# Separate 8 KB places for raw weight tiles and their high parts, and a retention output product in plain fp32

## The chip, the cores and the metric

One Trainium2 chip, eight of its cores. Every core computes the output of its own 128 tokens (of 1024). The metric is the device time of one launch in microseconds, that of the slowest core.

## The reference

One encoder layer over x of 1 x 1024 x 1024 in float32:

```
x = x + 0.5 * swiglu(rmsnorm(x), ffn1)             # over all 1024 tokens
q_r,k_r,v_r,g_r, q_a,k_a,v_a, gate_r,gate_a = rmsnorm(x) @ w_in
A = groupnorm(retention(q_r,k_r,v_r)) * silu(g_r) @ w_ret_out     # 512 -> 1024
B = window_attention(q_a,k_a,v_a, |n-m| <= 128)   @ w_att_out     # 512 -> 1024
x = x + (sigmoid(gate_r)*A + sigmoid(gate_a)*B) @ w_out
x = x + 0.5 * swiglu(rmsnorm(x), ffn2)             # 1024 -> 2 x 2752 -> 1024
y = rmsnorm(x)
```

## The kernel before

Each core computes the first feed-forward layer for all tokens (the first 650 us or so, not touched here), and after it everything else for its own 128 tokens, except the keys and values, which it projects for all eight chunks of tokens.

Everything after the first feed-forward layer reads its weights as 60 tiles, numbered in the order of `TILES`: a tile is 128 partitions x 2048 float32 (1 MB; `f_rest.0` and `f_rest.1` are 128x1536). Tile 0 is kv_a, 1 and 2 q_a, 3 to 6 k and v, 7 to 12 gate0 to gate2, 13 and 14 q, 15 and 16 g, 17 and 18 att, 19 and 20 gate3, 21 and 22 ret (w_ret_out), 23 to 26 mix (w_out), 27 to 59 the second feed-forward layer: tiles of `f_gate{g}`, `f_up{g}` and `f_out{g}` for blocks g of 512 hidden columns, then `f_rest.0`, `f_rest.1`, `f_out4.0`, `f_out4.1`, `f_out5.0`.

Products are made at near float32 precision from operands in a rounded format (fp32r). A tile's life has four steps. SyncE's queue loads it (`load_tile`). ScalarE copies the raw tile into a rounded high part (`tile_high`, line 1281). VectorE subtracts the high part from the raw tile (`tile_low`, line 1771) and writes the low part over the raw tile, in the same place. TensorE makes each product of three matmuls, left high x right high, left high x right low, left low x right high (`three`, line 933). The left operand (128 tokens) is split the same way: `y_hi` and `y_lo` for the retention branch, `m_hi` and `m_lo` for the merged branches, `x2_hi`, `x2_lo` and `h_hi`, `h_lo` in the second feed-forward layer.

The places: `slot_plan` gives each tile one of nine slots. A slot is a pair of 8 KB (per partition) places, one for the high part, one for the raw tile that becomes the low part. Six slots are contiguous; three (from slot 6 on) are chunk slots: column ranges of the arrays of the first stage, which open once those columns are read for the last time (after v4, v6 and gate3); their rows in memory are of 1 KB each. A tile gets the slot that opens first, and a slot opens again, both halves at once, when TensorE has ended the last group that reads its tile. `group_done` counts TensorE's groups in the order of `GROUPS`, and `ended(name)` is the count after a group. All loads stand in one queue in tile order, each behind a wait on `group_done`.

The order of work on each engine is written out by hand. TensorE, from the end of the attention part on: y, att0, att1, gate3.0, turn_y (transpose of the gated retention output), gate3, ret0, ret1, turn_m0 (transpose of half of the merged branches), mix with tiles 23 and 24 for half 0, turn_m1, mix with tiles 23 and 24 for half 1, mix0, mix1.2, turn_x0, mix1, then f_gate0.0, turn_x1 and the rest of block 0, and for g = 1 to 4: f_gate(g), turn_h(g-1), f_up(g), f_out(g-1). It ends with turn_h4 (before f_rest), f_rest, f_out4.0, turn_h5, half of f_out4.1, last0, f_out4, last1. The transposes are lines 951, 1210 and 1211. VectorE, from gated attention on: gate_attention(0), gate_attention(1), merge(0), tile_low(23), low_merged(0), merge(1), tile_low(24), tile_low(25), low_merged(1), tile_low(26), tile_low(27). In block g of the feed-forward layer ScalarE has tile_high of f_out(g-1).0, silu_hidden(g), high_hidden(g-1), tile_high of f_out(g-1).1, and four more tile_highs; VectorE has the matching tile_lows, low_hidden(g-1) and gate_hidden(g) (lines 2339 and 2332).

## Time and profile before

| | us |
|---|---|
| runs of the kernel before | 973.08, 973.89, 1014.32; median 973.89 |
| the profiled execution | 977.06 |
| its span, slowest core (core 1) | 975.3 |
| spans of the other cores | 963.6 to 973.7 |
| TensorE busy, core 1 | 929.7 (95%) |
| VectorE / ScalarE / GpSimd busy | 670.6 / 455.5 / 336.4 |

Times in the profile count from the first instruction of a core. The span lacks 1.8 us of the execution's time. A busy time says how long an engine had an instruction in it, not that the end waited for it.

### The profile page before, as it was taken

The page shows a single profiled execution, that of the slowest core. Times are in us where ns is not written, and L with a number is a line of the kernel's source. Part 1 is how long each engine was busy: PE and PEld are TensorE (multiplying, and loading weights), DVE is VectorE, ACT ScalarE, POOL GpSimd, SP SyncE. Part 2 cuts the span into 40 slices and gives each one's busy share as a digit, 9 for nine tenths or more (in the row PEclk, how much of TensorE's full clock was granted, in tenths as well). Part 3 has the DMA queues.
Part 4 walks back from the last instruction along what each step waited for, and adds up shares of the span by engine and source line. Part 5 has one row for each costly group of instructions (what it writes and reads, how often), then busy time and mean ns, then how long its engine had stood idle before and what let it go on. Part 6 is the DMA issues. An engine that isn't in the chain of part 4 may idle for free.

```text
span 975.3 us, 10807 instructions; the slowest of 8 cores (963.6 to 975.3 us)
## 1 busy us (share of the span) xinstructions
PE 929.7 (95%) x4137; PEld 754.6 (77%) x4137; DVE 670.6 (69%) x744; ACT 455.5 (47%) x519; POOL 336.4 (34%) x243
## 2 busy tenths in 40 slices
PE   5899999999999999998999999999999999899996
PEld 3687788888888888886778888878777878778864
DVE  4996775666657666657766767478664446889775
ACT  6552333332333333235555646355524333867664
POOL 3122543434344435456679678840000000000000
PEclk9799999999999999999999999999999999999999
DMA  8026324223322424449863565215503537799993
GB/s 240 22 66 162 115 73 136 98 87 119 119 87 97 134 71 123 147 134 268 246 195 106 175 195 140 65 56 200 179 1 132 164 103 232 235 320 327 323 309 108
DMA packets 66611, 148.96 MB, mean 153 GB/s; under 512 B 5248, under 2 KB 29184, under 8 KB 60672
## 3 DMA queue, kind: packets, MB, share of 16 engines
q1 hardware_dynamic: 54240, 135.86, 44.9%
q10 hardware_dynamic: 12320, 12.42, 4.5%
q8 instruction: 33, 0.54, 0.2%
q14 instruction: 18, 0.15, 0.0%
HBM read 127.54 MB, written 20.71 MB: 152 GB/s over the span
## 4 chain that ended last, share of the span: by engine, by line
PE 69%; DMA 9%; DVE 5%; ACT 3%; POOL 2%; issue 1%; SPq 0%; ACTq 0%; DVEq 0%
PE ps L776 47%; PE ps L933 19%; DMA wt_raw<-w 4%; DVE wt_lo L1771 2%; DMA b_lo<-wout 2%; POOL lo L2461 2%; DMA a_lo<-b_spill 2%; PE ps L1000 1%; ACT wt_hi L1281 1%; DMA t_lo<-b_spill 1%; DMA st_b<-win 1%; PE ps L951 1%; ACT hi L1375 1%; DVE x L1927 1%; PE ps L1008 1%
## 5 line engine op out<-in xcount | busy, mean ns | idle before, releaser
L1771 DVE TENSOR_TENSOR wt_lo<-wt_raw,wt_hi 128x2048 fp32r<-128x2048 f32 (+1 forms) x48 | 108.1, 2265 | 37.2 <-ACT wt_hi L1281 37.2
L1927 DVE SCALAR_TENSOR_TENSOR x<-ps,x 128x512 f32<-128x512 f32 x140 | 94.4, 687 | 54.0 <-PE ps L776 51.8
L1281 ACT ACTIVATE wt_hi<-wt_raw 128x2048 fp32r<-128x2048 f32 (+1 forms) x48 | 90.0, 1894 | 29.0 <-DMA wt_raw<-w 28.9
L2400 POOL TENSOR_TENSOR gb<-gb,rstd 128x512 f32<-128x512 f32 x21 | 44.9, 2138 | 160.3 <-DVE gb L1847 141.0
L933 PE MATMUL ps<-wt_hi,a_hi 128*128 128x512 f32 (+1 forms) x200 | 78.1, 391 | 2.0 <-ACT x_tok L1591 1.3
L933 PE MATMUL ps<-wt_lo,a_hi 128*128 128x512 f32 (+1 forms) x200 | 76.1, 381 | 0.0
L933 PE MATMUL ps<-wt_hi,a_lo 128*128 128x512 f32 (+1 forms) x200 | 76.0, 380 | 0.0
L776 PE MATMUL ps<-t_hi,hi 128*128 128x512 f32 x176 | 69.3, 394 | 4.5 <-DVE x L1927 3.9
L776 PE MATMUL ps<-t_hi,hi_b 128*128 128x512 f32 x168 | 65.6, 391 | 3.2 <-DVE gb L1847 3.1
L776 PE MATMUL ps<-t_lo,hi 128*128 128x512 f32 x176 | 68.5, 389 | 0.0
L776 PE MATMUL ps<-t_hi,lo 128*128 128x512 f32 x176 | 68.5, 389 | 0.0
L776 PE MATMUL ps<-t_hi,hi_a 128*128 128x512 f32 x168 | 66.0, 393 | 1.4 <-ACT diff L1338 1.4
L776 PE MATMUL ps<-t_lo,hi_a 128*128 128x512 f32 x168 | 65.8, 392 | 0.0
L776 PE MATMUL ps<-t_hi,lo_a 128*128 128x512 f32 x168 | 65.8, 392 | 0.0
L776 PE MATMUL ps<-t_hi,lo_b 128*128 128x512 f32 x168 | 65.4, 389 | 0.0
L776 PE MATMUL ps<-t_lo,hi_b 128*128 128x512 f32 x168 | 65.4, 389 | 0.0
L2520 POOL TENSOR_TENSOR g_tok<-g_tok,gn_gain 128x512 f32<-128x512 f32 x1 | 1.4, 1393 | 184.1 <-ACT g_tok L1672 184.1
L776 PE MATMUL ps<-a_hi,hi_a 128*128 128x512 f32 x160 | 62.2, 389 | 0.0
L776 PE MATMUL ps<-a_lo,hi_a 128*128 128x512 f32 x160 | 62.2, 389 | 0.0
L776 PE MATMUL ps<-a_hi,lo_a 128*128 128x512 f32 x160 | 62.2, 389 | 0.0
L1819 DVE TENSOR_TENSOR lo_b<-st_b,hi_b 128x1024 fp32r<-128x1024 f32 (+1 forms) x42 | 60.6, 1484 | 0.0
L776 PE MATMUL ps<-a_hi,hi 128*128 128x512 f32 x132 | 51.7, 392 | 3.6 <-POOL lo L2461 2.1
(383 smaller groups left out, 2364.9 us busy)
## 6 DMA issues: line engine op xcount, KB each, us to landing
wt_raw<-w SPq DMA_DIRECT2D x46, 1024.0 KB, 10.4
st_a<-win SPq DMA_DIRECT2D x21, 512.0 KB, 4.2
st_b<-win SPq DMA_DIRECT2D x21, 512.0 KB, 4.8
b_spill<-diff SPq DMA_DIRECT2D x41, 256.0 KB, 4.6
t_lo<-b_spill SPq DMA_DIRECT2D x20, 512.0 KB, 10.2
b_spill<-rawv SPq DMA_DIRECT2D x33, 256.0 KB, 5.0
x<-xT SPq DMA_DIRECT2D x16, 512.0 KB, 9.5
low_plain<-w SPq DMA_DIRECT2D x8, 1024.0 KB, 8.5
```

Of the source, the lines that this page charges most:

```text
L776: mm = pe.matmul(ps[:, bank, :], w(n), mv, start=opens and n == 0 and part == 0, stop=n == len(ks) - 1 and part == 2, skip_group_check=True)
L933: mm = pe.matmul(to, left[a], right[b][rows], start=first and part == 0, stop=last and part == 2, **kw)
L951: mm = pe.transpose(ps[:, bank, P * j:P * j + P], src(j), ident)
L1000: mm = pe.matmul(ps[:, h // 2, at_col:at_col + 2 * P], k_tok[:, P * h:P * h + P], flat(v_far[:, h, :, :]), start=c == 1 and h % 2 == 0, st ...
L1008: mm = pe.matmul(ps[:, 2 + a, 0:3 * P], qa_t[rows, a, :], ka_t[rows, :], start=True, stop=True)
L1281: act.activation(whole(wt_hi, t), whole(wt_raw, t), ACT.Copy).then_inc(tile_hi, 1)
L1375: h = act.activation(hi2[b][:, lo:hi, k0:k1, :], src[g], ACT.Copy)
L1771: dve.tensor_tensor(whole(wt_lo, t), whole(wt_raw, t), f32(whole(wt_hi, t)), ALU.subtract).then_inc(tile_lo, 1)
L1819: dve.tensor_tensor(slots1(lo_a, lo_b, lo, hi), staged(lo, hi), f32(slots1(hi_a, hi_b, lo, hi)), ALU.subtract).then_inc(lo1, 1)
L1927: dve.scalar_tensor_tensor(out=x[:, m, part], in0=ps[:, bank, :], scalar=0.5, in1=x[:, m, part], op0=ALU.mult, op1=ALU.add).then_inc(xacc, 1)
L2400: pool.tensor_tensor(gb[:, R], gb[:, R], rstd[:, R], ALU.mult).then_inc(g2_scaled, 1)
L2461: low = pool.tensor_tensor(lo2[b][:, lo:hi, k0:k1, :], src[g], f32(hi2[b][:, lo:hi, k0:k1, :]), ALU.subtract)
```

## The change

Places are given singly. There are twelve contiguous 8 KB units and eight chunk units of 1 KB rows (five of the columns of the chunk slots before, which open after v2, v4, v6, v6 and gate3, and three of columns that come free after turn_m1, mix1 and turn_x1). `unit_plan` gives each tile a raw unit (which becomes its low part) and, apart from it, a high unit. The load waits for the raw unit alone; `tile_high` waits for the load and then for the high unit. The high units in use after the key and value tiles are 4, 5, 13, 2 and 6, five of them; all others serve raw tiles.

The product with w_ret_out (tiles 21 and 22) is made of plain float32 matmuls, one for each 128x512 piece, out of the raw tile (`whole_product`, `retained`). Its left operand is one float32 copy `y_t`. These two tiles have no tile_high, no tile_low and no high unit, and TensorE waits for their load instead. The loads of gain2 and gain_out stand four and five tiles later in the queue.

```diff
@@ -100,6 +100,14 @@
 GROUPS = [part for step in GROUPS for part in ([step + ".0"] * (step in HALVED) + [step])]
 
 
+WHOLE = [t for t, name in enumerate(TILES) if name.partition(".")[0] in ("ret",)]
+
+
+def splits_before(t):
+
...
+SOLID_UNITS = 12
+CHUNK_UNITS = ("v2", "v4", "v6", "v6", "gate3", "turn_m1", "mix1", "turn_x1")
+ONCE = SOLID_UNITS + 2
+FIRST_PLACES = ((1, 0), (8, 4), (9, 5), (3, 2), (10, 6), (11, 7))
+RAW_UNITS = (1, 8, 9, 12, 14, 15, 16, 17, 18, 19)
+HIGH_UNITS = (0, 4, 5, 13)
+KEY_TILES = [TILE_AT[name] for name in ("k.0", "k.1", "v.0", "v.1")]
+KEY_HIGHS_KEPT = 2
+
+
+def unit_plan():
+
+    def soonest(pool, t):
+        flat_only = TILES[t].startswith("f_rest")
+        at, u = min(f for f in pool if f[1] < SOLID_UNITS or not flat_only)
+        pool.remove((at, u))
+        return at, u
+
+    opens = [0] * SOLID_UNITS + [ended(name) for name in CHUNK_UNITS]
+    raws = [(opens[u], u) for u in RAW_UNITS]
+    highs = [(opens[u], u) for u in HIGH_UNITS]
+    uses, plan = [0] * len(opens), []
     for t in range(len(TILES)):
 
-        at, s = min(f for f in free if f[1] < SOLID_SLOTS or not TILES[t].startswith("f_rest"))
-        free.remove((at, s))
-        uses[s] += 1
-        plan.append((s, at, uses[s]))
-        if s != ONCE:
-            free.append((last_use(t), s))
+        if t in WHOLE:
+            (raw_at, raw), high_at, high = soonest(raws, t), 0, None
+        elif t < len(FIRST_PLACES):
+            (raw, high), raw_at, high_at = FIRST_PLACES[t], 0, 0
+            raws = [f for f in raws if f[1] != raw]
+            highs = [f for f in highs if f[1] != high]
         else:
-            assert last_use(t) <= ended("gate3")
+            (raw_at, raw), (high_at, high) = soonest(raws, t), soonest(highs, t)
+        uses[raw] += 1
+        plan.append((raw, raw_at, uses[raw], high, high_at))
+        done = last_use(t)
+        assert ONCE not in (raw, high) or done <= ended("gate3")
+        if raw != ONCE:
+            raws.append((done, raw))
+        if high not in (None, ONCE):
+            kept = t not in KEY_TILES or KEY_TILES.index(t) < KEY_HIGHS_KEPT
+            (highs if kept else raws).append((done, high))
     return plan
 
 
-PLAN = slot_plan()
+PLAN = unit_plan()
 
...
+        unit_at = [AT_W + 8 * KB * n for n in range(4)] + [AT_BHI + 8 * KB * t for t in range(4)]
+        unit_at += [AT_BLO + 8 * KB * t for t in range(4)]
+        wt_part = [at(f"wt_part{u}", [P, 4 * HALF], F32R, offset=a) for u, a in enumerate(unit_at)]
+        wt_raw = [at(f"wt_raw{u}", [P, 4 * HALF], F32, offset=a) for u, a in enumerate(unit_at)]
...
-        wt_hi += [chunks(low_cols, 1), chunks(high_cols, 5), chunks(low_cols, 5)]
-        wt_lo += [chunks(low_cols, 3), chunks(low_cols, 5), chunks(high_cols, 0)]
-        wt_raw += [chunks(low_plain, 3), chunks(low_plain, 5), chunks(high_plain, 0)]
+        chunk_at = ((low_cols, low_plain, 1), (low_cols, low_plain, 3), (high_cols, high_plain, 5), (low_cols, low_plain, 5),
+                    (high_cols, high_plain, 0), (high_cols, high_plain, 2), (high_cols, high_plain, 4), (high_cols, high_plain, 6))
+        wt_part += [chunks(rounded, c) for rounded, _, c in chunk_at]
+        wt_raw += [chunks(plain, c) for _, plain, c in chunk_at]
...
-        y_hi, y_lo = (chunks(low_cols, 7, 1)[:, k:k + RH, :] for k in (0, RH))
+        y_t = chunks(low_plain, 7, 1)[:, 0:RH, :]
...
             def load_tile(t):
-                s, free_after, use = PLAN[t]
+                u, free_after = PLAN[t][:2]
                 need(sp, group_done, free_after)
                 src = w2[t, :, 0:width(t)]
-                if s >= SOLID_SLOTS:
+                if u >= SOLID_UNITS:
                     src = src.rearrange("p (k n) -> p k n", k=KT)
-                sp.dma_start(whole(wt_raw, t), src).then_inc(tile_loaded[s], 16)
+                sp.dma_start(raw_of(t), src).then_inc(tile_loaded[u], 16)
...
-                if TILES[t] == "mix.3":
+                if TILES[t] == "f_up0.1":
                     sp.wait_ge(group_done, ended("gate3"))
                     sp.dma_start(gain2, norm_rows[0, :, :].rearrange("p (k n) -> p k n", k=KT)).then_inc(gain2_loaded, 16)
-                elif TILES[t] == "f_gate1.1":
+                elif TILES[t] == "f_gate2.1":
                     sp.wait_ge(group_done, ended("ret1"))
                     sp.dma_start(flat(gain_out[:, :, :]), norm_rows[1, :, :]).then_inc(gain_out_loaded, 16)
...
             def wait_tile(t):
 
-                pe.wait_ge(tile_lo, t + 1)
+                if t in WHOLE:
+                    pe.wait_ge(tile_loaded[PLAN[t][0]], 16 * PLAN[t][2])
+                else:
+                    pe.wait_ge(tile_lo, splits_before(t) + 1)
 
             def three(to, left, t, start, n, first, last, **kw):
 
-                right = (columns(wt_hi, t, start, n), columns(wt_lo, t, start, n))
-                if PLAN[t][0] >= SOLID_SLOTS:
-                    to = two(to)
+                units = (PLAN[t][3], PLAN[t][0])
                 for part, (a, b) in enumerate(((0, 0), (0, 1), (1, 0))):
                     rows = slice(0, left[a].shape[0])
-                    mm = pe.matmul(to, left[a], right[b][rows], start=first and part == 0, stop=last and part == 2, **kw)
+                    mm = pe.matmul(to if units[b] < SOLID_UNITS else two(to), left[a], columns(units[b], start, n)[rows],
+                                   start=first and part == 0, stop=last and part == 2, **kw)
                 return mm
+
+            def whole_product(to, left, t, start, n, first, last):
+
+                u = PLAN[t][0]
+                moved = wt_raw[u][:, start:start + n] if u < SOLID_UNITS else \
+                    wt_raw[u][:, start // (2 * P):(start + n) // (2 * P), :]
+                return pe.matmul(to if u < SOLID_UNITS else two(to), left, moved, start=first, stop=last)
...
+            def retained(bank, i):
+                for j in range(2):
+                    t = TILE_AT[f"ret.{j}"]
+                    wait_tile(t)
+                    for kk in range(2):
+                        k = 2 * j + kk
+                        mm = whole_product(ps[:, bank, :], y_t[:, k, :], t, D * kk + HALF * i, HALF, k == 0, k == RH - 1)
+                    half_done(f"ret{i}", j, mm)
+                return mm
...
-            pe.wait_ge(low_done, parts_of("y"))
+            pe.wait_ge(copied, copy_of("y"))
             pe.wait_ge(g_silu, 1)
             begin("ret0")
-            branch(6, "ret", (y_hi, y_lo), 0).then_inc(group_done, 1)
+            retained(6, 0).then_inc(group_done, 1)
             pe.wait_ge(sig_done, 4)
-            mm = branch(7, "ret", (y_hi, y_lo), 1)
+            mm = retained(7, 1)
             begin("ret1")
             mm.then_inc(group_done, 1)
...
             def tile_high(t):
-                s, _, use = PLAN[t]
-                act.wait_ge(tile_loaded[s], 16 * use)
-                act.activation(whole(wt_hi, t), whole(wt_raw, t), ACT.Copy).then_inc(tile_hi, 1)
+                u, _, use, h, high_free = PLAN[t]
+                act.wait_ge(tile_loaded[u], 16 * use)
+                need(act, group_done, high_free)
+                high, raw_tile = high_of(t), raw_of(t)
+                act.activation(like(high, raw_tile), like(raw_tile, high), ACT.Copy).then_inc(tile_hi, 1)
...
-            tile_high(21)
-            tile_high(22)
             act.wait_ge(group_done, ended("turn_y"))
-            act.activation(y_hi, heads(ps[:, 3, :]), ACT.Copy).then_inc(high_done, 1)
+            act.activation(y_t, heads(ps[:, 3, :]), ACT.Copy).then_inc(copied, 1)
             sigmoid(3)
...
             def tile_low(t):
 
-                dve.wait_ge(tile_hi, t + 1)
-                dve.tensor_tensor(whole(wt_lo, t), whole(wt_raw, t), f32(whole(wt_hi, t)), ALU.subtract).then_inc(tile_lo, 1)
+                dve.wait_ge(tile_hi, splits_before(t) + 1)
+                high, raw_tile = high_of(t), raw_of(t)
+                dve.tensor_tensor(like(low_of(t), high), like(raw_tile, high), f32(like(high, raw_tile)), ALU.subtract
+                                  ).then_inc(tile_lo, 1)
...
-            tile_low(21)
-            dve.wait_ge(high_done, parts_of("y"))
-            dve.tensor_tensor(y_lo, heads(ps[:, 3, :]), f32(y_hi), ALU.subtract).then_inc(low_done, 1)
-            tile_low(22)
             gate_attention(0)
             gate_attention(1)
```

## Rows read from the trace of the kernel before

**Rows 1.** Spans and mean granted clock of two cores.

```profile
core 1: 975.3 us, clock 0.989
core 2: 973.7 us, clock 0.991
```

**Rows 2.** The page's slices (40 equal parts of the span): DMA engines' busy tenths.

```profile
DMA  8026324223322424449863565215503537799993
```

**Rows 3.** Chain that ended last, last 60 us, core 1 (start, length, what).

```profile
917.38 16.80 DMA wt_raw<-w
...
938.59 6.02 PE ps L933 x24
...
945.13 13.80 DMA wt_raw<-w
...
964.33 5.04 PE ps L933 x18
```

**Rows 4.** The same chain, 838 to 876 us.

```profile
842.64 2.29 DVE wt_lo L1771
...
844.98 4.38 PE ps L933 x18
...
852.47 2.21 DVE low_cols L1771
...
854.73 2.21 PE ps L933 x6
...
872.37 2.21 DVE wt_lo L1771
```

**Rows 5.** Busy time by stretch, core 1: length, PE, PEld, DVE, ACT, POOL, PEclk, DMA share, GB/s.

```profile
802.00:808.00 6.00, 6.00 (x30) 4.96 (x29) 4.38 (x12) 3.16 (x3) 0.00 (x0) 1.00 0.01 3
808.00:811.00 3.00, 3.00 (x19) 2.60 (x18) 3.00 (x3) 2.23 (x2) 0.00 (x0) 1.00 0.22 38
828.00:850.00 22.00, 21.09 (x107) 17.05 (x105) 17.95 (x17) 17.25 (x17) 1.39 (x1) 1.00 0.72 232
```

**Rows 6.** DMA packets by size, core 1, 885 to 895 us, then 925 to 932 us.

```profile
DMA packets 1095, 3.25 MB, mean 325 GB/s; under 512 B 48, under 2 KB 791, under 8 KB 791
```

```profile
DMA packets 374, 2.23 MB, mean 319 GB/s; under 512 B 34, under 2 KB 112, under 8 KB 112
```

**Rows 7.** Transposes of the hidden blocks on core 1: turn_h1, turn_h2, turn_h5.

```profile
902.51 0.27 PE L951 MATMUL ps<-ident,h_tok 128*128 128x128 f32 x1
...
919.33 0.60 PE L951 MATMUL ps<-ident,h_tok 128*128 128x128 f32 x4
...
961.74 0.33 PE L1210 MATMUL ps<-ident,h_tok 128*128 128x128 f32 x1
```

**Rows 8.** Core 2: turn_h2, and the end of its chain.

```profile
920.58 0.38 PE L951 MATMUL ps<-ident,h_tok 128*128 128x128 f32 x2
```

```profile
962.79 5.04 PE ps L933 x18
...
967.85 0.70 DVE x L2377
```

**Rows 9.** Chain, core 1: fp32 matmuls (L1008, L1081, L1000) beside split ones (L933).

```profile
739.51 5.45 PE ps L933 x24
744.96 2.77 PE ps L1008 x8
...
785.49 3.63 PE ps L1081 x12
...
824.18 1.74 PE ps L1000 x8
```

**Rows 10.** Groups of 870 to 960 us, core 1: busy us, mean ns, idle before and releaser.

```profile
L1771 DVE TENSOR_TENSOR wt_lo<-wt_raw,wt_hi 128x2048 fp32r<-128x2048 f32 x21 | 47.7, 2288 | 10.2 <-ACT wt_hi L1281 10.2
```

```profile
L1281 ACT ACTIVATE wt_hi<-wt_raw 128x2048 fp32r<-128x2048 f32 x21 | 39.9, 1915 | 17.5 <-DMA wt_raw<-w 17.4
```

**Rows 11.** The DMA queue's own waits from 800 us on: total us, times, longest.

```profile
SPq L693 <- PE ps L933: 116.7, 32, 12.7
```

More of the change, by code:

```diff
@@ L100 @@
 GROUPS = [part for step in GROUPS for part in ([step + ".0"] * (step in HALVED) + [step])]
+WHOLE = [t for t, name in enumerate(TILES) if name.partition(".")[0] in ("ret",)]
+def splits_before(t):
+    return t - sum(w < t for w in WHOLE)
 def ended(name):
@@ L126, in last_use @@
     return ended(f"{name}.{part}" if f"{name}.{part}" in GROUPS else name)
-SOLID_SLOTS = 6
-CHUNK_SLOTS = ("v4", "v6", "gate3")
-ONCE = SOLID_SLOTS + 1
-def slot_plan():
-    free = [(0, s) for s in range(SOLID_SLOTS)] + [(ended(name), SOLID_SLOTS + n) for n, name in enumerate(CHUNK_SLOTS)]
-    uses, plan = [0] * len(free), []
-    for t in range(len(TILES)):
-        at, s = min(f for f in free if f[1] < SOLID_SLOTS or not TILES[t].startswith("f_rest"))
-        free.remove((at, s))
-        uses[s] += 1
-        plan.append((s, at, uses[s]))
-        if s != ONCE:
-            free.append((last_use(t), s))
-        else:
-            assert last_use(t) <= ended("gate3")
+SOLID_UNITS = 12
[16 more added lines that the diff above has]
+    uses, plan = [0] * len(opens), []
+    for t in range(len(TILES)):
+        if t in WHOLE:
[4 more added lines that the diff above has]
+            highs = [f for f in highs if f[1] != high]
+        else:
+            (raw_at, raw), (high_at, high) = soonest(raws, t), soonest(highs, t)
[8 more added lines that the diff above has]
+            (highs if kept else raws).append((done, high))
     return plan
-PLAN = slot_plan()
+PLAN = unit_plan()
 KB = 1024
@@ L368, in block_program @@
         group_done = sem("group_done")
-        tile_loaded = [sem(f"tile_loaded{s}") for s in range(len(wt_hi))]
+        tile_loaded = [sem(f"tile_loaded{s}") for s in range(len(wt_raw))]
         tile_hi, tile_lo = sem("tile_hi"), sem("tile_lo")
@@ L416, in width, with whole, raw_of, low_of @@
             return 8 * REST if TILES[t].startswith("f_rest") else 4 * HALF
-        def whole(slots, t):
-            s = PLAN[t][0]
-            return slots[s][:, 0:width(t)] if s < SOLID_SLOTS else slots[s]
-        def columns(slots, t, start, n):
-            s = PLAN[t][0]
-            return slots[s][:, start:start + n] if s < SOLID_SLOTS else slots[s][:, start // (2 * P):(start + n) // (2 * P), :]
+        def whole(places, u, t):
+            return places[u][:, 0:width(t)] if u < SOLID_UNITS else places[u]
+        def raw_of(t):
+            return whole(wt_raw, PLAN[t][0], t)
+        def low_of(t):
+            return whole(wt_part, PLAN[t][0], t)
+        def high_of(t):
+            return whole(wt_part, PLAN[t][3], t)
+        def like(a, b):
+            if len(a.shape) >= len(b.shape):
+                return a
+            return a.rearrange("p (k n) -> p k n", k=KT)
+        def columns(u, start, n):
+            if u < SOLID_UNITS:
+                return wt_part[u][:, start:start + n]
+            return wt_part[u][:, start // (2 * P):(start + n) // (2 * P), :]
         ROPED = ["k0", "ka0", "ka1", "ka2", "qa"] + [f"k{c}" for c in range(1, 6)] + ["q", "k6", "k7"]
@@ L436, in halves @@
             return a.rearrange("p (g f d) -> p g f d", g=g, f=2)
-        COPIES = ["ka", "qa", "k", "q", "states"]
-        SPLIT = ["att", "y", "m0", "m1", "x0", "x1"] + [f"h{g}" for g in range(FG + 1)]
+        COPIES = ["ka", "qa", "k", "q", "states", "y"]
+        SPLIT = ["att", "m0", "m1", "x0", "x1"] + [f"h{g}" for g in range(FG + 1)]
         def copy_of(name):
```

6 lines of the change are left out of this document (removed).

## The prediction

> **What bounds the kernel now.** I read the spans of all cores first. The slowest core, core 1, ends at 975.3 us, core 2 at 973.7 [rows 1]: any of them can set the time after a change, so each step below is done for both. The page's slices show where the memory traffic lies: DMA engines at nine tenths or more in slices 36 to 39 (853 to 951 us), and slack before them [rows 2]. The chain of waits says what that does. In its last 60 us there are two long DMA pieces, loads of weight tiles issued at 917.38 and 945.13 that took 16.80 and 13.80 us, with TensorE idle at the end of each [rows 3]. The queue's own waits tell why loads aren't issued sooner: 116.7 us, in 32 waits, on TensorE's groups, which is the wait for a slot [rows 11]. ScalarE waits 17.4 us for tiles to land between 870 and 960 us, VectorE in turn 10.2 us for ScalarE [rows 10].
>
> How much of that reaches TensorE is seen by the transposes of the hidden blocks. From turn_h1 (902.51) to turn_h2 (919.33) core 1 takes 16.82 us, and that holds 72 matmuls of 512 columns; at 5.45 us for 24 [rows 9] these need 16.4 us, and the transposes the rest. So up to 919 us TensorE runs without a gap, although loads are already late for ScalarE. Behind it, to turn_h5 (961.74) it takes 42.4 us [rows 7]. Without waits it would take 16.8 (the same pattern to turn_h3), 11.3 (48 matmuls, 10.9, and a transpose, 0.35) and 7.2 (f_rest, 24 matmuls of 384 columns, 4.1 by the same rate; 12 matmuls, 2.7; a transpose): 35.3 us. The gap is 7.1 us. Behind turn_h5 come 0.2 for the transpose, 6 matmuls of 1.4 us and the last 18 in 5.04 us [rows 3]: 6.6 us, while it takes 7.6 now. The stretch from 842 to 875 us has another bound: VectorE's written order. The chain goes through tile_lows which end at 844.9, 854.7 and 874.6, each with TensorE behind it [rows 4].
>
> **The change, part by part.**
>
> *Retention product.* 24 split matmuls (5.45 us by [rows 9]) go, 8 plain float32 ones of 512 columns come. Four of 256 columns took 1.74 us, two instructions each (L1000), so one of 512 costs 0.87 and eight 6.9 us. The bounds: four of 384 columns and 64 rows took 2.77 us (L1008), 0.92 for 512 columns, 7.4 in all; six of 512 columns, but with 64 output rows, took 3.63 us (L1081), 4.8 for eight, another shape and thus the far end. So this term lies between -0.6 and +2.0 us; I take +1.5, as L1000 has the same full shape. Against it stands the wait for tile 22's low part: VectorE's subtraction ends at 844.9, TensorE starts behind it at 844.98 [rows 4], some 0.7 us of idle time, and the change removes it, with two tile_lows (2.29 each), two tile_highs (1.9 each) and `y_lo`. The copy `y_t` stands where `y_hi` stood, and its cover is the second half of gate3 (2.7 us). Together: ret1 ends 0.8 us later at most, I take 0.6. The removed VectorE work buys nothing more: what is late next is turn_m0, then `m_hi`, `m_lo`, merge(1) and tile_low(24) (ends 854.7 [rows 4]), and all of these start from the end of ret1. So that whole row moves with it, and the 2 us gap of TensorE at 852 to 854 stays, as does the one at 874.6. The start of the feed-forward block moves by +0.6 us.
>
> A rule of the notes speaks to this term. The Trainium skill, FP8 and Floating Point Precision, TensorE Precision Notes, has true FP32 as four passes through the array, which against three split products would make 5.45 into 7.3 us, 0.4 more than I take. The trace's 1.74 us for 1024 columns is nearer to 6.9.
>
> *Loads.* I ran both plans. Tiles 24 to 29 wait now for g, att1.0, gate3.0, gate3, gate3, ret1.0; after the change for v7, v7, g.0, g, att1.0, gate3.0. At gate3 three more tiles are issued, at mix1 five, in the feed-forward block six. This helps only if the engines have idle time there. They have: from 808 to 811 us they are 0.22 busy (tile 19 now waits for k7.0, then for v6), from 828 to 850 us 0.72 busy [rows 5]. That is 2.3 plus 6.2, 8.5 us of full-rate traffic. 802 to 808 us stays idle, since no place opens there. The last load, issued at 945.13 and landed at 958.93 [rows 3], then lands near 950. Core 1 needs its two parts for last0 at about 956.8 (919.33 + 0.6 + 35.3 + 1.6), thus its landing by 952.6 (1.9 us for tile_high and 2.3 for tile_low [rows 10]). The margin is 2.6 us, and greater for the tiles before it. So the loads' gaps go altogether, and TensorE is late next.
>
> More of the tiles lie in chunk units: of tiles 24 to 59 fifteen, where nine did. Rows of 1 KB might load slower. In 885 to 895 us 791 of 1095 packets were small, in 925 to 932 us 112 of 374, and the rates were 325 and 319 GB/s [rows 6]: at full load no difference. The Trainium skill, Perfetto Trace Analysis, What "DMA-bound" means, says that large descriptors are what matter in such a stretch. By that rule each further chunk tile would cost some time and eat of the 2.6 us; the rows don't show it.
>
> *High units.* Five of them. tile_high of tile t now waits until TensorE has ended tile t-5, which leaves four tiles, 10.9 us, for tile_high (1.9), tile_low (2.3) and whatever is queued before them. The tightest is f_out(g-1).1: its tile_high stands behind silu_hidden(g) and high_hidden(g-1), some 1.3 us after f_gate(g) ends. Its low part is due 8.5 us after that end and ready after 5.5. Queued behind a waiting tile_high on ScalarE are the same two, and TensorE's turn_h and VectorE's gate_hidden depend on them. I find every such wait over before what it could hold back. Cost nothing, cover 3 us.
>
> *gain2* is issued at about the same time (it waits for gate3), but behind some eight tiles' traffic; by the 3.2 us for 1 MB of [rows 6] it lands near 853 and is read at 864. Nothing.
>
> **The sum.** Last matmul on core 1: 919.33 + 0.6 + 35.3 + 6.6 = 961.8, now 969.4. On core 2: 920.58 + 0.6 + 41.9 = 963.1, now 967.85 [rows 8]. Core 2 becomes the slowest. Its tail from there to the end of the span is 5.9 us: 969.0, and with 0.3 for what may remain at turn_h5, 969.3. That is 6.0 us less than 975.3. The profiled execution of 977.06 becomes 971.1. The median of the runs is 973.9, which is 3.2 below the profiled one; less 6.0 that is 967.9.
>
> **The rivals.**
>
> *The head start is smaller than counted.* If traffic to all cores in 828 to 850 us runs slower than in later stretches, or the queue holds the loads, a few us of the waits before turn_h4 and last0 stay. Half of the 8.5 us lost leaves 1.6 us of lateness at the end, more in the middle: 3 us gained in place of 6, 971. For it: eight cores load at once. Against it: the rates of [rows 6] were reached while all eight loaded.
>
> *The places don't do what they are for.* If the traffic is bound throughout by something that the plan doesn't move, the last landing stays at 958.9, the end behind it too, and the product's price is hidden under that wait. Time 974. Against it is the idle share of [rows 5].
>
> *High units become the bound, and it gets slower.* The place is f_out(g-1).1 and the four tiles behind it. The cover is 3 us. From more than that on, one subtraction more in VectorE's queue (2.29 us) before each group's tile, TensorE waits once in each of five blocks: +11.5, of which the -6.0 is to be taken: 979.4. VectorE would have 6 subtractions, one low_hidden and one gate_hidden, 15.2 us in each 16.8, so it is near. Against it: from turn_h1 to turn_h2 VectorE did all of this already without holding TensorE up.
>
> *Core 2 gains as core 1 does.* If the waits in front of turn_h2 on core 2 (it is 1.2 us behind core 1) go too, and the product costs nothing, 965.
>
> **How the numbers follow.** Forecast (966.5 to 969.5) 0.50, smaller head start 0.18, no effect 0.08, high units 0.08, greater gain 0.16. The measurement can tell about 2% (19.5 us) from no change; neither the forecast nor any rival reaches that, so within 2% has 0.96, and I leave 0.02 to each side for what I don't see. The range takes in the greater gain and the two small ones with the bounds of the float32 price: 963.5 to 974.5.
>
> **What would show it.** In the profile after: DMA share near 1.0 from 811 us on and falling off about 950; eight float32 matmuls pieces from 843 to 850 us, turn_m0 0.6 us later; turn_h2 to turn_h5 in 35.3 us on every core; ScalarE no longer waiting for DMA but for TensorE in tile_high; core 2 or its like slowest, all cores closer together. I would be wrong if TensorE has gaps before 919 us that name a tile_high or tile_low, if the last landing isn't before 953 us, or if the granted clock stands at 1.2 GHz for many microseconds behind the gap at 852 us.

## Result, and the profile after

The median of eight executions is 989.4 us, where 967.9 was forecast, in 963.5 to 974.5. For the kernel before, the median of eight is 1004.9, above the 973.9 us that the prediction started from: in five of the eight executions of each kernel some cores ran at a lower granted clock, and the others took 967.1, 967.8 and 969.9 us after, and 973.1, 973.9 and 976.3 before. By these the kernel after takes 0.9932 of the time of before, 95% interval 0.9907 to 0.9958: 0.7% less, where 6.0 of 977.06 us, 0.6%, was forecast. In the profiled execution of after cores 6 and 7 end at 980.9 and 985.0 us with a granted clock of 0.96 and aren't used here. The other six end at 956.6 to 964.2 us, among them:

```profile
core 0: 959.0 us, clock 0.991
core 1: 964.2 us, clock 0.996
core 2: 963.1 us, clock 0.990
```

Core 1 ends 11.1 us sooner than in [rows 1]. Not all of that is the change's. The first stage, up to the transposes that begin the last part (turn_y), differs from one execution to the next on every core; core 1's turn_y came at 839.6 us before and at 836.5 after. So what follows is counted from turn_y to the end of the span. It was 131.3 to 135.6 us before, mean 133.8, and is 126.7 to 128.3 on the six cores after, mean 127.5.

Busy time by stretch on core 1 after, the same columns as [rows 5]:

```profile
808.00:811.00 3.00, 3.00 (x15) 2.47 (x14) 3.00 (x4) 0.00 (x0) 0.00 (x0) 1.00 1.05 339
828.00:850.00 22.00, 20.43 (x80) 13.72 (x78) 12.95 (x17) 13.24 (x14) 1.09 (x1) 1.00 1.00 329
880.00:910.00 30.00, 30.00 (x137) 24.81 (x136) 28.09 (x17) 23.10 (x16) 0.00 (x0) 1.00 1.01 319
910.00:940.00 30.00, 30.00 (x138) 24.82 (x137) 25.26 (x15) 20.07 (x14) 0.00 (x0) 1.00 0.99 307
```

The DMA engines' idle share of [rows 5] is filled: 1.05 and 1.00 of full load where it was 0.22 and 0.72. TensorE is busy for the whole of 910 to 940 us. But look at the last column. At a share of 1.00 the engines moved 322 GB/s before, in both of the last two stretches:

```profile
880.00:910.00 30.00, 30.00 (x137) 24.82 (x137) 26.50 (x16) 22.02 (x15) 0.00 (x0) 1.00 1.01 322
910.00:940.00 30.00, 28.88 (x128) 22.90 (x127) 23.03 (x13) 18.32 (x11) 0.00 (x0) 1.00 1.00 322
```

After they move 319 and 307. One core doesn't settle this: the eight cores of before lie between 309 and 332 GB/s in these two stretches. The mean of the eight is 322 and 322 before, 322 and 307 after. (On cores 3 and 5 of after the second stretch takes in the end of the loads, at a share of 0.94 and 0.98.) More of the packets are small. In the same windows as [rows 6] (885 to 895 us, then 925 to 932) it is 93% and 86% now, where it was 72% and 30%. The rates beside them, 314 and 320 GB/s against 325 and 319, don't tell yet whether that is the cause; the experiments do.

```profile
DMA packets 2089, 3.14 MB, mean 314 GB/s; under 512 B 48, under 2 KB 1944, under 8 KB 1944
```

```profile
DMA packets 1142, 2.24 MB, mean 320 GB/s; under 512 B 36, under 2 KB 977, under 8 KB 1014
```

The chain that ended last on core 1 after, in two pieces, which answers to [rows 3, 4, 7, 9]:

```profile
836.49 0.66 PE ps L1004 x4
837.15 2.76 PE ps L978 x12
839.91 6.87 PE ps L987 x16
846.78 0.45 PE ps L1004 x4
...
849.90 2.21 DVE wt_part L1835
...
852.15 1.66 PE ps L978 x6
853.81 0.45 PE ps L1004 x4
```

```profile
915.82 16.36 PE ps L978 x72
932.18 0.44 PE ps L1004 x4
932.61 10.93 PE ps L978 x48
943.55 0.44 PE ps L1004 x4
943.98 4.21 PE ps L978 x24
...
950.66 2.20 DVE high_cols L1835
...
953.30 5.04 PE ps L978 x18
```

L978 are the split matmuls, L987 the plain ones, L1004 transposes, L1835 tile_low, L1346 tile_high. From 915 to 950 us TensorE goes from matmul to matmul, and no DMA stands in the chain. turn_h2 to turn_h5 takes 35.55 to 35.57 us on all six cores (39.6 to 42.7 before). What is left on core 1 is at the very end: a tile_low that ends at 952.86 in front of last0, which costs it 1.0 us against cores 0 and 2 (turn_h5 to the end 13.4 us against 12.4). The last tile landed at 947.91, and what follows stands behind it on ScalarE and VectorE:

```profile
947.93 1.92 ACT L1346 ACTIVATE wt_part<-high_plain 128x2048 fp32r<-128x2048 f32 x1 [0.94 <-DMA high_plain<-w]
949.76 0.40 ACT L1780 ACTIVATE h_gate<-ps,x_inv 128x192 f32<-128x192 f32 x1
...
950.24 0.42 DVE L2393 SCALAR_TENSOR_TENSOR h_tok<-ps,x_inv,h_gate 128x192 f32<-128x192 f32 x1 [0.93 <-ACT h_gate L1780]
```

The gate of the last hidden block (`h_gate`) waits behind this tile_high, the product `h_tok` waits for `h_gate`, and only behind `h_tok` come the tile_low and `h_lo`, 0.4 us. From the landing to last0 it is 5.4 us. ScalarE's groups, 870 to 960 us, to be read beside [rows 10]:

```profile
L1346 ACT ACTIVATE wt_part<-wt_raw 128x2048 fp32r<-128x2048 f32 (+1 forms) x15 | 27.6, 1858 | 3.4 <-DMA wt_raw<-w 2.0 <-PE ps L978 1.4
L1346 ACT ACTIVATE wt_part<-high_plain 128x2048 fp32r<-128x2048 f32 x7 | 13.4, 1910 | 3.7 <-DMA high_plain<-w 2.9 <-PE ps L978 0.8
```

With the smaller groups of this line ScalarE waited 8.7 us for tiles to land, where it was 25.2 counted in the same way, and 2.2 us for a high unit.

### The profile page after: what moved, and what is told of

Its sections match the earlier page's. It is cut to its first block, busy times and chain, and to the rows that moved or that the text cites. A ratio compares the mean times of both kernels' runs of the same rounds, so it can differ in the third digit from the quotient of the medians.

```text
span 985.0 us, 10838 instructions; the slowest of 8 cores (956.6 to 985.0 us)
## 1 busy us (share of the span) xinstructions
PE 949.7 (96%) x4129; PEld 774.1 (79%) x4129; DVE 665.2 (68%) x741; ACT 450.7 (46%) x517; POOL 335.0 (34%) x243
## 4 chain that ended last, share of the span: by engine, by line
PE 83%; DVE 5%; DMA 5%; ACT 3%; POOL 2%; issue 2%; SPq 0%; ACTq 0%; DVEq 0%
PE ps L820 56%; PE ps L978 22%; POOL lo L2522 2%; DMA x<-xT 1%; DMA a_lo<-b_spill 1%; PE ps L1053 1%; DVE x L1872 1%; PE ps L1004 1%; DVE wt_part L1835 1%; DVE a_lo L1854 1%; DMA t_lo<-b_spill 1%; PE ps L987 1%; ACT wt_part L1346 1%; PE ps L1061 1%; DMA b_lo<-wout 1%
## 5 line engine op out<-in xcount | busy, mean ns | idle before, releaser
L978 PE MATMUL ps<-wt_part,a_hi 128*128 128x512 f32 (+1 forms) x392 | 120.1, 385 | 2.0 <-ACT x_tok L1656 1.3
L978 PEld LDWEIGHTS ps<-wt_part,a_hi 128*128 128x128 f32 x392 | 72.2, 190 | 17.1 <-DVE wt_part L1835 1.7
L1835 DVE TENSOR_TENSOR wt_part<-wt_raw,wt_part 128x2048 fp32r<-128x2048 f32 (+1 forms) x33 | 73.7, 2253 | 13.4 <-ACT wt_part L1346 13.4
L978 PE MATMUL ps<-wt_part,a_lo 128*128 128x512 f32 (+1 forms) x200 | 76.1, 381 | 0.0
L820 PE MATMUL ps<-t_hi,hi_a 128*128 128x512 f32 x168 | 68.5, 408 | 1.8 <-ACT diff L1403 1.8
L820 PE MATMUL ps<-t_lo,hi_a 128*128 128x512 f32 x168 | 68.3, 407 | 0.0
L820 PE MATMUL ps<-t_hi,lo_b 128*128 128x512 f32 x168 | 68.0, 405 | 0.0
L820 PE MATMUL ps<-t_lo,hi_b 128*128 128x512 f32 x168 | 68.0, 405 | 0.0
L1346 ACT ACTIVATE wt_part<-wt_raw 128x2048 fp32r<-128x2048 f32 (+1 forms) x33 | 61.3, 1885 | 5.9 <-DMA wt_raw<-w 4.5
L1409 ACT ACTIVATE ub<-ps 128x512 f32<-128x512 f32 x20 | 12.0, 599 | 94.6 <-PE ps L820 94.6
```

The lines of the kernel that those rows point to most:

```text
L820: mm = pe.matmul(ps[:, bank, :], w(n), mv, start=opens and n == 0 and part == 0, stop=n == len(ks) - 1 and part == 2, skip_group_check=True)
L978: mm = pe.matmul(to if units[b] < SOLID_UNITS else two(to), left[a], columns(units[b], start, n)[rows], start=first and part == 0, stop=la ...
L1346: act.activation(like(high, raw_tile), like(raw_tile, high), ACT.Copy).then_inc(tile_hi, 1)
L1409: act.activation(ub[:, R] if to is None else to, ps[:, set_at, :], ACT.Copy).then_inc(u2_copied, 1)
L1835: dve.tensor_tensor(like(low_of(t), high), like(raw_tile, high), f32(like(high, raw_tile)), ALU.subtract).then_inc(tile_lo, 1)
```

## The experiments

The first four ran on one chip (before: median 976.7 us of 26 executions). Small rows, fewer chunk tiles (e5), lows sooner and the first run of both had a second chip in common, three high units and the repeats of e5 and of both a third, and the last run of both a fourth. On these before itself scattered between 993.8 and 1086.1 us; no ratio to before is given, and only the part from turn_y on is used, on cores with a granted clock of 1.00 in the feed-forward blocks. That part repeats within some 0.1 us from core to core where nothing waits for a load and the clock doesn't dip behind turn_m0 (last section; a dip costs 1.5 us).

| kernel | ratio to before, 95% | turn_y to the end, us | turn_h2 to turn_h5, us | GB/s, 880 to 910 / 910 to 940 us |
|---|---|---|---|---|
| before | | 131.3 to 135.6 | 39.6 to 42.7 | 322 / 322 |
| the whole change | 0.9953, 0.9937 to 0.9970 | 127.9 to 130.7 | 35.6 to 37.6 | 315 / 306 |
| places only | 0.9954, 0.9936 to 0.9973 | 127.9 to 129.1 | 35.6 to 37.4 | 313 / 309 |
| product only | 1.0013, 1.0000 to 1.0027 | 132.2 to 134.8 | 39.0 to 42.5 | 324 / 322 |
| old load times | 1.0039, 1.0021 to 1.0057 | 133.9 to 137.0 | 40.9 to 43.7 | 315 / 315 |
| small rows | | 141.8 to 144.5 | 45.2 to 47.6 | 297 / 298 |
| fewer chunk tiles | | 126.6 to 128.3 | 35.6 | 327 / 328 |
| lows sooner | | 126.3 to 128.9 | 36.3 to 39.7 | 320 / 317 |
| both of these | | 124.5 to 126.7 | 35.6 to 36.6 | 327 / 318 |
| three high units | | 134.2, 135.9 | 36.2 | not compared |

Rates are means of eight cores. "Fewer chunk tiles" and "both" stand for their runs together (10 and 24 cores; the rates of "both" from e7 and e9, where two cores end their loads before 940 us; e11 has 327 / 328). In the last five rows turn_y stands up to 40 us later in the trace than in the others, so that these windows hold other tiles of the row of loads; where it matters below it is said.

**c0_whole_change.** The kernel after, unchanged, beside its parts.

> The changed kernel once more, for a profile on an undisturbed chip and beside the others. Ratio to before 0.9932 as measured, 6 to 7 us less. Theory (the loads' head start): turn_h2 to turn_h5 takes 35.3 to 35.7 us on every core, the last load lands before 953 us, retention product 0.6 to 0.8 us longer (turn_y to turn_m0 10.1 us in place of 9.4). Rival (the gain lies in the time before the second half of the kernel, by chance of the executions, since the profiled execution reached turn_y 1 to 7 us earlier than the one of before): the ratio comes out at 1.000 +- 0.002 here.

972.4 us, ratio 0.9953: 4.6 us less than before. The interval overlaps that of the first comparison. On five cores a piece of the loads' waits is left. Core 0, the last part of its chain:

```profile
937.71 0.95 PE ps L978 x5
938.66 14.98 DMA high_plain<-w
...
956.40 2.20 DVE high_cols L1835
...
959.04 5.04 PE ps L978 x18
```

The last tile, issued at 938.66, lands at 953.64, not near 950. last0 follows its low part. Counted from turn_y, the last tile lands at 110.8 to 114.4 us on the eight cores, mean 112.3 (before 117.4; on the six cores of the first profile 110.5).

**e1_places_only.** The units are kept; the product is split again, with tile_high and tile_low of tiles 21 and 22 and `y_lo`.

```diff
-WHOLE = [t for t, name in enumerate(TILES) if name.partition(".")[0] in ("ret",)]
+WHOLE = []
...
-            retained(6, 0).then_inc(group_done, 1)
+            branch(6, "ret", (y_hi, y_lo), 0).then_inc(group_done, 1)
```

> Separate raw and high units, retention product split in three as before. Head-start theory: all of the gain and the price of the plain product back: 0.6 us faster than the whole change, ratio 0.992 to 0.993; turn_y to turn_m0 9.4 us again. Rival (the gain comes from the two conversions less on ScalarE and VectorE): ratio 0.998 to 1.001. A third (the two more conversions delay the five high units): 1 to 2 us slower than the whole change, 0.994 to 0.995.

972.2 us, ratio 0.9954: the same as the whole change. turn_y to turn_m0 takes 9.56 to 9.61 us, against 10.12 with the plain product. So the gain is the places' alone, and the product's 0.5 us is hardly seen at the end. The stages say why: turn_h2 comes 1.3 us sooner behind turn_y than in c0 (means; 0.5 by the product, the rest because one core has the clock's dip and not five), and 0.8 of it is lost again behind turn_h2, since the last tile lands no sooner than in c0, 112.1 us behind turn_y.

**e2_product_only.** The reverse: `slot_plan` and the nine slots of before, with the plain product.

```diff
+WHOLE = [TILE_AT["ret.0"], TILE_AT["ret.1"]]
...
-            branch(6, "ret", (y_hi, y_lo), 0).then_inc(group_done, 1)
+            retained(6, 0).then_inc(group_done, 1)
```

> Nine slots as before, only the retention product in plain float32 (tiles 21 and 22 not split, y_t in place of y_hi and y_lo). Head-start theory: nothing gained; the 0.7 us that the product costs are hidden behind the last landing or appear: ratio 1.000 to 1.001, turn_y to turn_m0 10.1 us, last landing at 958 us as before. Rival (conversions): ratio 0.993 to 0.997.

978.1 us, ratio 1.0013: no gain, at most 0.27% of loss. The loads are as late as before (TensorE 28.90 of 30 us busy in 910 to 940 on core 0, in 28.88 before on core 1), and its rates are those of before.

**e3_old_load_times.** The kernel after, but no tile's load may be issued sooner than the slot plan allowed; the two gains' loads go back to their places in the queue.

```diff
+PLAN = [(u, max(at, slot[1]), *rest) for (u, at, *rest), slot in zip(unit_plan(), slot_plan())]
```

> The whole change, but each load waits at least for the group that it waited for before; so places, high units and the product are new, the issue times old. Head-start theory: the gain is gone, ratio 0.999 to 1.001, turn_h2 to turn_h5 42 us on the cores that load late, last landing near 958 us. Rival (separate high parts help by themselves, or more places in rows of 1 KB cost): another time, under 0.997 or over 1.003.

980.4 us, ratio 1.0039, slower than before. Two things follow. The time of issue is the whole gain: with it 0.9953, without it 1.0039, 8.4 us, with some 2.4 to either side by the two intervals (6.5 us by the means from turn_y to the end, 128.9 and 135.4). And the change has a cost that the gain covers. This kernel differs from "product only" in the new units, and in them alone: no load is issued under a later condition. Its loads move 315 GB/s where those move 322 to 324, the last one lands 119.1 us behind turn_y where it is 117.1, and from turn_y to the end it takes 135.4 us where it is 133.4: 2.0 us, and all of it in the loads. The ratio is 0.0026 higher, 2.5 us, but by the two intervals this could be anything from 0.3 to 4.7.

**e4_small_rows.** The kernel before; each of its 60 tiles is read in rows of 1 KB, from a weight array with a gap behind every 1 KB. Nothing else differs.

```diff
-                src = w2[t, :, 0:width(t)]
...
+                src = w2[t, :, :].rearrange("p (k n) -> p k n", k=KT)[:, 0:width(t) // 256, 0:256]
```

> The kernel before, with nothing changed but the loads of the 60 tiles: all of them in rows of 1 KB (rows of 320 floats in memory of which 256 are read), where only twelve were. Theory (small rows cost rate at full load; in the runs so far 322 GB/s with nine chunk tiles of the last 36, 307 to 316 with fifteen): the rate between 880 and 940 us falls to 290 to 305 GB/s, turn_h2 to turn_h5 grows by 3 to 8 us, ratio 1.004 to 1.009. Rival (the lower rate in the changed kernel comes from more loads being under way at once, not from rows): the rate stays at 320 to 323 GB/s, ratio 0.999 to 1.001.

Core 0, stretches as above:

```profile
880.00:910.00 30.00, 29.02 (x131) 22.96 (x130) 27.16 (x21) 23.35 (x22) 0.00 (x0) 1.00 0.98 293
910.00:940.00 30.00, 27.81 (x118) 20.96 (x116) 19.87 (x11) 16.39 (x10) 0.00 (x0) 1.00 0.99 298
```

All tiles in 1 KB rows move 297 GB/s at full load, 8% less than 322, and turn_y to the end grows by some 9 us; turn_h1 to turn_h2 takes 18.3 to 22.0 us in place of 16.8. All its tiles are alike, so the place of the windows doesn't matter. Small rows do cost here. (The gaps in memory are a part of this that no run takes out.) Three kernels on this one chip stand in a row: seven tiles of the last 36 in 1 KB rows 327 and 329 GB/s (e5), fifteen 320 and 317 (e6), all 297 and 298.

**e5_raw_solid.** The kernel after, with the roles exchanged in part: three chunk units serve as high units and more contiguous ones as raw. Of tiles 24 to 59 seven are loaded in 1 KB rows, where the change has fifteen and before nine. (The high parts of the three tiles in front of f_rest are also held to chunk units.)

```diff
-RAW_UNITS = (1, 8, 9, 12, 14, 15, 16, 17, 18, 19)
-HIGH_UNITS = (0, 4, 5, 13)
+RAW_UNITS = (1, 8, 9, 12, 14, 18, 19)
+HIGH_UNITS = (0, 4, 5, 13, 15, 16, 17)
...
-KEY_HIGHS_KEPT = 2
+KEY_HIGHS_KEPT = 0
```

> The changed kernel with raw tiles kept to contiguous units as far as there are any and high parts in chunk units: seven tiles of the last 36 load in 1 KB rows in place of fifteen, six high units in place of five, twelve or thirteen raw units in place of fourteen. Small-rows theory: rate 320 to 323 GB/s, last landing 2 to 4 us sooner, the waits of 0.2 to 2.0 us between turn_h4 and turn_h5 and of 1 us before last0 gone: 1 to 2 us faster than the whole change, ratio to before 0.9935 to 0.9945. Rival (rows don't matter, the traffic under way does): 0.995 to 0.996 as the whole change. A third (fewer raw units load later): 0.996 to 0.998.

Core 0:

```profile
880.00:910.00 30.00, 29.25 (x131) 23.41 (x130) 28.55 (x20) 28.10 (x23) 0.00 (x0) 1.00 1.01 327
910.00:940.00 30.00, 30.00 (x138) 24.82 (x137) 25.95 (x15) 20.39 (x15) 0.00 (x0) 1.00 1.00 334
```

The loads move 327 to 329 GB/s, more than before's 322 with nine such tiles; the chip and the place of the windows may have a part in that. What counts is that turn_h4 to turn_h5 and the stretch from there to the end are at 7.4 and 12.4 us on all cores with the full clock: no wait for a load is left. The plan moves two things at once, the rows and the times at which units open, and no run parts them. Cores 4 and 5 spent the feed-forward blocks at a granted clock of 0.81 and are left out.

**e10_raw_solid_again.** The same kernel on another chip.

> Raw tiles in contiguous units alone, once more beside the kernel before. Small-rows theory: ratio 0.9935 to 0.9945; turn_h4 to turn_h5 7.4 us on every core. Rival (rows don't matter): as the whole change, 0.995 to 0.996, with waits of 0.2 to 2.0 us there on five or more cores.

The same on cores 0, 1, 6 and 7 (35.55 to 35.57 us, 327 GB/s), and cores 2 to 5 at 0.81.

**e6_lows_sooner.** The kernel after, aimed at the 2 us gap of TensorE behind turn_m0: tile_high(23) before sigmoid(3), tile_low(23) between the two gate_attentions, tile_low(24) right behind merge(0).

```diff
             gate_attention(0)
+            tile_low(23)
             gate_attention(1)
...
             merge(0)
-            tile_low(23)
+            tile_low(24)
```

> The changed kernel with two subtractions earlier in VectorE's order: tile_low(23) ahead of the second gated attention half, tile_low(24) behind merge(0), and tile_high(23) ahead of the last sigmoid. The time that the plain product freed on VectorE is used so. Theory (that part of the chain is VectorE's written order): the 2 us gap of TensorE behind turn_m0 goes, turn_m0 to turn_m1 5.0 us in place of 7.0, and with it the stretch at 1.2 GHz behind it on the cores that have one (1 to 2 us). But the loads' end is fixed by the traffic: where the last landing already holds turn_h5 up, half of this or less is seen: ratio 0.991 to 0.995. Rival (another wait in the row takes its place, such as sigmoid or low_merged): turn_m0 to turn_m1 stays over 6.5 us, 0.995 to 0.996.

turn_m0 to turn_m1 takes 4.89 to 4.91 us on all eight cores, where it takes 7.03 and more with the change. Core 4 goes from turn_m0 through m_hi, m_lo and 12 matmuls to turn_m1 with no tile_low in between:

```profile
841.96 0.45 PE ps L1004 x4
...
842.43 0.61 ACT high_cols L1753
...
843.06 0.70 DVE high_cols L2347
...
843.80 3.04 PE ps L978 x12
846.84 0.45 PE ps L1004 x4
...
926.20 15.55 DMA high_plain<-w
```

The last row says where part of it goes: the last load is in the chain again, and turn_h4 to turn_h5 rises to 8.1 to 11.5 us (7.4 to 9.4 with the change). TensorE arrives sooner, the load doesn't.

**e7_both, e9_both_again, e11_both_third.** The edits of e5 and e6 together, on three chips.

> Both edits, raw tiles in contiguous units and the two subtractions earlier. If each theory holds they need each other: TensorE 2 to 4 us sooner at the feed-forward block, and loads that keep up with it: ratio 0.990 to 0.992. If the landing is the bound whatever the rows: 0.993 to 0.995.

> Both edits once more (raw tiles in contiguous units, two subtractions sooner) beside the kernel before on an undisturbed chip. From the last 136 us, read on all cores of the run before it: turn_m0 to turn_m1 4.9 in place of 7.0, no stretch at 1.2 GHz behind it, turn_h4 to turn_h5 7.4 to 8.4, 12.4 to 13.5 behind it; 125 to 127 us from turn_y to the end against 134 in the kernel before: 8 to 9 us, ratio 0.990 to 0.992. Rival (what is gained at the end is lost in the spread of the first stage): 0.993 to 0.996.

> Both edits (raw tiles in contiguous units, two subtractions sooner) a third time, for a timed ratio. On the undisturbed cores of the run before (cores 0, 1, 6, 7) the stretch from turn_y to the end takes 124.5 us, in the kernel before it took 131 to 136. So 8 to 9 us are gained on the slowest core: ratio 0.990 to 0.992. Rival (the slowest core is set by the spread of the first stage, and that spread is as large as the gain): 0.993 to 0.997.

The two add up. Of 24 cores 19 take 124.5 to 124.8 us from turn_y to the end, five 125.7 to 126.7: 9 us less than before's mean of 133.8, 4 less than the change's 128.9 in c0. Core 0 of the second of these runs (its line numbers are one higher) has no wait for a load in these blocks:

```profile
882.73 16.36 PE ps L979 x72
...
933.13 10.94 PE ps L979 x48
...
944.50 6.96 PE ps L979 x36
```

Their medians were 1006.7, 1004.6 and 1006.3 us beside 1012.0, 1010.5 and 1016.9 for before, but single executions lie between 985.0 and 1092.6, so what the version is worth as a time stays unmeasured; the stage times point to 4 us under the change.

**e8_three_highs.** The kernel after with three high units in place of five.

```diff
-KEY_HIGHS_KEPT = 2
+KEY_HIGHS_KEPT = 0
```

> The changed kernel with three high units in place of five (units 2 and 6 go to raw tiles): tile_high of tile t waits for the end of tile t-3, which leaves two tiles, 5.5 us, for 1.9 + 2.3 us and the queues. It tests the rival that high units bound the kernel, from the side where it must show. My theory (five leave 3 us of cover, the written order of ScalarE and VectorE eats some 4 us once in each block): TensorE gets waits of 1 to 3 us in each block, turn_h1 to turn_h2 18 to 20 us in place of 16.8 and turn_h2 to turn_h5 38 to 42: ratio 0.998 to 1.006. Rival (the conversions stand so loosely that three are enough): 16.8 us as before, ratio 0.995.

Core 0, waits from 830 us on (engine, line, what for: total us, times, longest):

```profile
ACT wt_part L1346 <- PE ps L978: 38.5, 20, 14.0
...
PE ps L1004 <- DVE y_tok L2323: 2.9, 1, 2.9
```

The high units now hold ScalarE for 38.5 us, and the end is later. But not where I looked for it: the three blocks from turn_h0 to turn_h3 keep their 16.80, 16.81 and 16.79 us. The price lies ahead of the feed-forward blocks: 2.7 us before turn_y (168.2 from the transposes of x to it, 165.4 before), 1.5 from it to turn_m0, 3.3 and 1.3 on either side of turn_x0 (core 0). The 1.5 us is the clock's: behind the wait in front of turn_y the granted clock is 0.57 from 859 to 862 us, and the transposes and the second half of gate3 take 1.12 and 3.81 us where core 1 of after has 0.66 and 2.76. Why the blocks are spared no run shows. (The plan moves more than the high units: sixteen raw units in place of fourteen, and twelve of the last 36 tiles in 1 KB rows.) With five units nothing of all this is seen.

## Why the prediction was right and wrong

Two steps failed: the last one of the sum, which puts the measured time outside the range, and one of the mechanism, the price of 1 KB rows, which the total of the gain doesn't show. The margin in front of last0 was sized wrongly as well.

*The absolute time, the step that puts 989.4 us outside the range: wrong.* "The median of the runs is 973.9, which is 3.2 below the profiled one; less 6.0 that is 967.9" takes 973.9 as what would be measured. It was the median of three runs, one of them at 1014.3, and in eight executions before itself came to 1004.9, so that the starting value was 31 us off, five times the change. The sum has no term for this and gives no reason, although one of its three runs lay 4% above the other two. That three executions of after (967.1 to 969.9) lie about 967.9 doesn't mend this; the median lies 15 us above the range.

*What bounds the kernel, and the head start: right.* The loads' time of issue is the whole gain (c0 against e3), the idle shares of [rows 5] were filled to 1.00, and turn_h2 to turn_h5 fell to 35.6 us on the six cores used of the profiled execution; 35.3 was forecast.

*The retention product: right, both parts.* The eight plain matmuls take 6.87 us, forecast 6.9. By the Trainium skill, FP8 and Floating Point Precision, TensorE Precision Notes (four passes for true FP32) the estimate was 7.3; [rows 9] had the better price. turn_y to turn_m0 grows from 9.57 to 10.12, forecast +0.6. At the end it is worth nothing either way (e1 against c0), where the sum had +0.6. The 2 us gap behind turn_m0 stayed, as forecast; it is the written order, since e6 closed it by moving two tile_lows and a tile_high.

*1 KB rows cost nothing: wrong.* The step is "at full load no difference", from 325 and 319 GB/s in [rows 6]. One core and windows of 7 to 10 us can't show 2 to 3%, as single cores of before scatter from 309 to 332 even over 30 us. On one chip the means of eight cores are 324 and 322 with nine chunk tiles of 36 (e2), 315 and 315 or 315 and 306 with fifteen (e3, c0); on another 327 and 329 with seven, 320 and 317 with fifteen, 297 and 298 with all. The Trainium skill, Perfetto Trace Analysis, What "DMA-bound" means, holds that large descriptors matter in such a stretch; the runs agree with it, with 8% between all small rows and nine tiles of small rows. The price is 2.0 us by the stages and 2.5 by the ratios (e3 against e2), a term that the sum puts at nothing.

*The margin of 2.6 us in front of last0: mis-sized.* It was worked out as a landing near 950 against one needed by 952.6, on core 1 thus 110.4 and 113.0 us behind turn_y. Three things ate it. In c0 the landing comes at 112.3 (mean), 1.9 us late; the lower rates (315 and 306 GB/s in place of 322 over the 60 us of full load) make some 2 us, an estimate. From the landing to last0 it takes 5.4 us and not the 4.2 of tile_high and tile_low alone, as `h_gate`, `h_tok` and `h_lo` stand in the row too. And core 1 of before had a dip of the clock that core 1 of after hadn't (last section), so that TensorE came to last0 1.5 us sooner than counted, by chance.

From this the waits can be worked out. Unhindered, turn_h5 stands 115.8 us behind turn_y with the dip (core 2 of after) and 114.3 without (core 0), and last0 1.5 us behind it. Less 5.4, the last tile may land 111.9 or 110.4 us behind turn_y. What is later comes out as a wait: core 1 of after, without the dip, landed at 111.4 and lost 1.0; core 0 of c0, with it, at 113.6 and lost 1.7 (0.6 in front of turn_h5, as `h_tok` waits too, and 1.1 in front of last0). The estimate fits the other cores of both profiles as well; in c0 cores 1, 2 and 3 (with the dip, 110.8 to 111.7) lose nothing. Why core 0 of c0 lands at 113.6, when its own rates were 322 and 312, no run takes apart.

*The end behind turn_h5.* 13.5 us on core 1 was to fall by 1.0 with the loads' waits. It fell to 12.4 on four cores of six, to 13.0 on core 4 and stayed at 13.4 on core 1, for the reasons just given; so core 1 stayed the slowest of the six, and not core 2 as forecast.

*High units cost nothing: right*, and now with its edge: with five ScalarE waits 2.2 us and TensorE nothing, three cost some 9 us (e8, two cores), and almost none of it in the place (f_out(g-1).1) that I had named as the tightest.

*The rivals and the sum.* By the ratios of the four kernels on one chip the product is +1.3 us (e2), the new units +2.5 (e3 against e2), the head start -8.4 (c0 against e3), together the -4.6 of c0; that they add up says nothing, as each is counted from the one before it. By the means from turn_y to the end they are -0.3, +2.0 and -6.5, together -4.9. The sum had +0.6, nothing and, from -6.0, some -6.6. So that -6.0 lies near the measured 0.7% and 4.6 us is in part luck: by the ratios a head start that is worth more than forecast covers a price that wasn't in the sum, and by the stages a product that costs nothing covers part of it. "The head start is smaller than counted" comes nearest to c0, though by another mechanism: not the early stretch was slow (329 GB/s in 828 to 850) but the late one. "The places do nothing" falls by e1, "high units bound" by the unchanged groups of 16.8 us.

## What to carry to other kernels

Before giving loads an earlier start, count what is added to each of them: here the added places had 1 KB rows, and 2.0 of 6.5 us (by the stages) were paid back in rate. Read a rate over tens of microseconds and all cores before calling two row sizes equal, and try the places with short rows where only engines write, as e5 did. Take as the starting value of an absolute time the median of many executions, or forecast the ratio alone. And when a wait is removed upstream, ask at once whether the loads downstream keep up: e6 alone gave back part of its 2 us, together with faster loads it kept them.

## What the runs showed of the hardware

With many loads outstanding the issuing instruction itself takes long. Core 0 of c0, SyncE's queue (start, length):

```profile
913.26 9.16 SPq L737 DMA_DIRECT2D high_plain<-w  x1
922.46 7.10 SPq L737 DMA_DIRECT2D wt_raw<-w  x3
929.61 0.62 SPq L737 DMA_DIRECT2D high_plain<-w  x1
930.27 8.34 SPq L737 DMA_DIRECT2D low_plain<-w  x1
938.66 5.76 SPq L737 DMA_DIRECT2D high_plain<-w  x1
```

A single issue takes 0.6 us or up to 9.2 us, and each instruction begins where the one before it ends, so that the queue waits for no place in this stretch, and the last tile is issued when the queue gets to it. The last load lands 15.0 us behind its issue; at 315 GB/s that is 4.7 MB under way. But the bytes under way alone don't explain it. On core 0 of e10, where fewer tiles are in 1 KB rows, the five contiguous tiles issued from 911 to 925 us took the queue 0.33 us each, with six other tiles under way. In e4, where every tile is in 1 KB rows, three issues take 11.7 us with two or three tiles under way:

```profile
wt_raw<-w SPq DMA_DIRECT2D x5, 1024.0 KB, 20.7
```

```profile
925.27 11.71 SPq L694 DMA_DIRECT2D wt_raw<-w  x3
```

The first row is e10's (number of loads, KB of each, median us from issue to landing), the second e4's. So it looks as if the small rows under way, more than the bytes, hold the issue up; this is read from these rows, and no run tests it. Whether still more places would help in the kernel after isn't shown either.

The other surprise is the granted clock. In three profiled executions, those of e5, e8 and e10, twelve cores in all had a granted clock of 0.81 for the whole second feed-forward layer, and groups of 16.80 us took 19.43. Core 4 of e10:

```profile
870.00:900.00 30.00, 30.00 (x118) 25.02 (x117) 27.30 (x16) 20.63 (x14) 0.00 (x0) 0.81 1.01 327
```

What sets it no run tells. A shorter dip is met with the 2 us gap behind turn_m0: on some cores of each kernel that has it the clock falls behind it, to 1.2 GHz for some 3 us (c0, core 0, whose granted clock was 0.75 from 855 to 858 us and 0.53 in the two behind):

```profile
858.00:860.00 2.00, 2.00 (x9) 1.73 (x8) 0.46 (x1) 1.09 (x2) 0.00 (x0) 0.53 1.12 370
```

turn_m0 to turn_x0 takes 16.3 us there in place of 14.8. With the gap closed none of 32 cores showed it. For predictions of such small changes it matters: core 1 of before had this dip and core 1 of after hadn't, 1.5 us that neither kernel owns.
